# A DeltaNet scan without its product of constants into unread columns

## The diff under test

The two lines with the product of constants go; everything else is as it was.

```diff
                         m.then_inc(sems[f"u_pk{q}"], tally(f"u_pk{q}"))
-                    if what == "seed" and s_ and q == 0:
-                        pe.matmul(ps[:, 0, P:512], ident, rope_row[:, 0:512 - P], start=(q == 0), stop=True, skip_group_check=True)
                     if what == "seed":
                         pe.wait_ge(sems[f"u_start{q}"], nth(f"u_start{q}", s_ + 1))
```

## The computation

```python
def gated_delta_chunked(q, k, v, log_g, beta, state0):
    ...
    a_mat = jnp.where(strict, jnp.einsum('bhncd,bhnsd->bhncs', kb, k) * decay, 0.0)
    lhs = a_mat + jnp.eye(c_, dtype=a_mat.dtype)
    rhs = jnp.concatenate([kb * jnp.exp(g_cum)[..., None], v * beta], axis=-1)
    wu = lax.linalg.triangular_solve(lhs, rhs, left_side=True, lower=True)
    ...
    def step(s, inp):
        w_i, u_i, kt_i, gl_i, qd_i, qk_i = inp
        s_new, v_new = _delta_update(s, w_i, u_i, kt_i, gl_i)
        o_i = jnp.einsum('bhcd,bhde->bhce', qd_i, s) + jnp.einsum('bhcs,bhse->bhce', qk_i, v_new)
        return s_new, o_i
```

## Where the time went without the edit

| what | value |
|---|---|
| time, median of 3 runs | 3862.26 us (3859.83 to 3867.43) |
| profiled execution: its own time / its span | 3850.23 us / 3848.4 us |
| TensorE (PE) busy | 3624.5 us, 94% of the span |
| VectorE (DVE) / ScalarE (ACT) / GpSimd (POOL) busy | 50% / 29% / 30% |
| mean granted TensorE clock | 0.967 |
| line 1321, the product of constants | 36 instructions of 538 ns median, from 795.5 to 2973.7 us |
| from this product to the next one, first layer, at 931.57 and 955.14 us | 23.57 us |
| the same, second layer, at 2899.99 and 2927.56 us | 27.57 us |

### Profiler output for the unedited kernel

How to read it: one execution, slowest core, us unless ns; L and a number is a source line. 1 busy time by engine, 2 the same in 40 slices (tenths; PEclk the granted TensorE clock), 3 DMA queues, 4 the chain that set the end, 5 groups by cost and what they waited for, 6 DMA issues and landing times.

```text
span 3848.4 us, 79751 instructions
## 1 busy us (share of the span) xinstructions
PE 3624.5 (94%) x34326; PEld 3037.5 (79%) x34326; DVE 1905.9 (50%) x3404; ACT 1102.2 (29%) x2541; POOL 1171.4 (30%) x997
## 2 busy tenths in 40 slices
PE   6999999889899999999997999999899999999998
PEld 4778888777778888888886778888677778888886
DVE  4455555556555333333347365556455564444445
ACT  3454234345322111011114454242344231111112
POOL 1431100155205232323322331200354144434432
PEclk8999999999899999999998999999899999999998
DMA  4240000100100110101011220000100111111111
GB/s 187 88 176 25 32 23 12 56 4 4 62 22 33 35 42 33 44 33 44 33 53 55 88 110 12 23 23 23 40 4 4 56 44 55 44 44 54 44 51 58
DMA packets 30696, 180.49 MB, mean 47 GB/s; under 512 B 2624, under 2 KB 8256, under 8 KB 15168
## 3 DMA queue, kind: packets, MB, share of 16 engines
q1 hardware_dynamic: 29104, 173.53, 12.2%
q10 hardware_dynamic: 1296, 2.61, 0.2%
HBM read 167.74 MB, written 8.39 MB: 46 GB/s over the span
## 4 chain that ended last, share of the span: by engine, by line
PE 82%; DVE 8%; ACT 4%; issue 2%; POOL 1%; DMA 1%; PEld 1%; ACTq 0%; PEldq 0%; DVEq 0%; SPq 0%; POOLq 0%
PE ps L1528 40%; PE ps L870 10%; PE ps L880 7%; PE ps L903 4%; PE ps L1006 2%; PE ps L1048 2%; PE ps L1339 2%; PE ps L1348 1%; PE ps L1313 1%; PE ps L1091 1%; PE ps L1376 1%; PE ps L1409 1%; PE ps L1113 1%; PE ps L912 1%; DVE Yn L2596 1%
## 5 line engine op out<-in xcount | busy, mean ns | idle before, releaser
L1528 PE MATMUL ps<-Yn_parts,ring_parts 128*128 128x512 f32 (+1 forms) x3888 | 800.3, 367 | 2.2 <-DVE Yn_parts L2862 1.9
L1528 PEld LDWEIGHTS ps<-Yn_parts,ring_parts 128*128 128x128 f32 x3888 | 671.4, 189 | 128.0 <-DVE Yn_parts L2862 5.2
L1528 PE MATMUL ps<-temp_parts,ring_parts 128*128 128x512 f32 (+1 forms) x2560 | 729.3, 371 | 3.1 <-ACTq L2134 1.6
L3171 POOL TENSOR_TENSOR ring_parts<-ring,consts 128x2048 fp32r<-128x2048 f32 x62 | 286.2, 4617 | 1088.9 <-DMA ring<-in_ff 1088.9
L1528 PEld LDWEIGHTS ps<-temp_parts,ring_parts 128*128 128x128 f32 x2560 | 462.2, 188 | 91.0 <-DVE Hn_parts L2810 3.9
L2756 DVE SCALAR_TENSOR_TENSOR Xn<-ps,mods,Xn 128x256 f32<-128x256 f32 (+1 forms) x364 | 251.6, 691 | 555.9 <-PE ps L1528 498.2
L870 PE MATMUL ps<-ring_parts,Xn_parts 128*128 128x256 f32 x2560 | 506.2, 293 | 12.2 <-DVE Hn_parts L2340 8.9
L1528 PE MATMUL ps<-Hn_parts,ring_parts 128*128 128x512 f32 (+1 forms) x1280 | 469.5, 367 | 0.0
L2133 ACT ACTIVATE Yn<-ps 128x256 f32<-128x256 f32 (+1 forms) x160 | 88.5, 553 | 1238.2 <-PE ps L1528 1238.2
L870 PEld LDWEIGHTS ps<-ring_parts,Xn_parts 128*128 128x128 f32 x2560 | 418.7, 196 | 14.3 <-issue 9.6
L870 PE MATMUL ps<-ring_parts,Hn_parts 128*128 128x256 f32 x1280 | 367.7, 287 | 0.0
(11 more groups left out here) (356 smaller groups left out, 5449.7 us busy)
## 6 DMA issues: line engine op xcount, KB each, us to landing
ring<-in_ff SPq DMA_DIRECT2D x64, 1024.0 KB, 4.8
ring<-in_ada SPq DMA_DIRECT2D x22, 2048.0 KB, 8.5
ring<-in_halves SPq DMA_DIRECT2D x26, 1024.0 KB, 4.9
Xn<-in_x SPq DMA_DIRECT2D x2, 2560.0 KB, 10.9
Hn<-in_ada SPq DMA_DIRECT2D x2, 2048.0 KB, 20.8
Xn<-in_x SPq DMA_DIRECT2D x2, 2048.0 KB, 21.4
kept_x<-Xn SPq DMA_DIRECT2D x4, 1024.0 KB, 4.4
Xn<-kept_x SPq DMA_DIRECT2D x2, 2048.0 KB, 10.0
```

Source lines behind the costliest of these rows:

```text
L1528: m = pe.matmul(ps[:, bank, 0:hi - lo], w[a][:, k, j * P:(j + 1) * P], x[b][:, k, lo:hi], start=(k == 0 and part == 0), stop=(k == k_n - 1 ...
L3171: link(TT(by(half_hi[s]), by(half[s]), spread(ones, 1, HALF // P), ALU.mult))
```

## Measured

The kernel now needs 0.59% more time.

Without the product the kernel takes 3888.44 us (median of 8 runs, 3878.92 to 3897.11) against 3861.97 us (8 runs, 3851.30 to 3875.92): a ratio of 1.0059 with a 95% interval of 1.0042 to 1.0076. That is 26.5 us slower by the medians, for two lines less. (The ratio is not the quotient of the two medians, which would be 1.0069; by it the loss is about 23 us.)

The account below looks back on a forecast made before the run. The prediction took the scan as a chain between engines, not limited by TensorE at this spot. Four more clock falls, 16 us, against 0 to 2 us of gain gave about 3862 + 14 = 3876 us, range 3856 to 3912 us.

Parts of the forecast that it names:

- No direct gain: At the scan's seeds: the chain of waits bypasses product and seeds; gain about 0, 4.7 us if all 18 seeds lay on it.
- Falls of the clock as the price: In the 18 scan steps: without the product TensorE idles longer, so more clock falls are expected, 4.0 us each.
- four more: In the scan steps: four further falls of the granted clock at 4.0 us each, 16 us lost.
- possible gain: In the scan: 0 to 2 us gained by removing the product, set against the 16 us loss.

## Looking back

### Why the prediction was right, and which size was off

**The main cause.** In a step of the scan TensorE waits in a short gap: between the products called `b`, the last ones ahead of the seeds, and the Gram products behind the seeds. Without the product of constants it waits there for 1.54 us in place of 0.77 us in a usual step, and the granted clock falls from 2.4 to 1.2 GHz. TensorE, which is 84% of the chain of waits in the step at 928 us, then works on at half speed for 3 to 27 us. In the profiled executions the clock fell 16 times in the two scans, 15 times in this gap, in place of 4 times, none in this gap; the time at the low clock went from 33 to 160 us; the scans became 39.0 us longer and the rest of the program 0.1 us. By the medians the kernel lost 26.5 us.

That the work in this gap is the cause, and neither its being held back nor the sum of work, was shown by runs. With the product moved to the other side of the first seed, so that it holds no first seed back, the kernel took 3860.19 us (0.9994 of the kernel before). With a longer wait in place of the product it took 3888.34 us (1.0050), as after the change. With the same product in a part of the step where TensorE doesn't wait it took 3896.36 us (1.0075), and the clock fell 11 times in the gap. With a second such product in the gap the waits shrank to at most 0.4 us a step, the clock never fell there, and the kernel took 3856.93 us (0.9982). With the product in the first layer alone, that layer's scan took 206.4 us and the other 222.9 us in one execution.

**No direct gain: right.** The prediction said that the chain of waits passes over product and seeds, by way of ScalarE's exponent arguments, to the Gram products. These start 2.99 us after `b` now and started 2.98 us after it. The first seed comes 0.21 us sooner after its transpose, and the Gram products don't start sooner for it.

**Falls of the clock as the price: right in kind, too small in number.** The term was "four more" falls at 4.0 us, 16 us, less 2 us for a possible gain. In the profiled execution there were twelve more (15 new ones at the seeds, 3 fewer elsewhere), and they cost 39.0 / 12 = 3.3 us each on average. At this price the 26.5 us of the medians are some eight more falls (an estimate). So the price was nearly right, and the number too small. Four was a guess: the profile before had no fall in this gap, and the long step that the price was read from had its fall 11.6 us after `b`, in another part of the step. The predicted 14 us of loss became 26.5 us; that this is inside the range, 3856 to 3912 us, is owed to its width.

The average hides two sizes. In four of the 18 steps the clock fell at the seeds for 20 to 27 us; they took 28.8 to 31.9 us, against 23.2 to 23.7 us of the three steps without a fall there. That is some 25 of the 39.0 us (an estimate from these times).

**What could have told more.** The gap could be summed up beforehand. With the product a step waits about 0.77 us between `b` and the Gram products (0.34 + 0.43 us in the step at 931 us before the change), and the transpose that the first seed needs ends 0.51 us after the end of `b` (931.64 to 932.15 us), a wait that only the product filled. Without it a step waits 0.56 + 0.55 + 0.43 = 1.54 us, twice as much (the step at 928 us after the change), and 15 of the 18 steps saw a fall there. That is a reason to put the number of falls nearer to the number of gaps than to a few.

The Trainium skill, in "TensorE: Matmul & The Clock Gate", section "A second HAM failure mode: psum-queue depth-cycling", describes a kernel in which TensorE idles for very short times between groups of matmuls, and the clock swings between its two levels. This case's traces agree: two or three waits of 0.2 to 0.8 us in each of these gaps, and 16 falls in two scans.

### What to carry to other kernels

A product whose output nobody reads isn't free to remove: look at what TensorE would do in its place, add up the waits of that gap, and look at the granted clock of the stretch, not at TensorE's busy share, which stayed at 94% here while its busy time went up by 35.6 us with less work. In this kernel the filler work had to stand in the gap itself: with the same product 4.5 to 8 us behind `b` the clock fell 16 times all the same, and the kernel took 3896.36 us. And when TensorE's busy time grows while its instructions get fewer, compare the same instruction in the two traces (0.42 and 0.65 us for the same eight seed matmuls) before looking for a new wait.

### What the hardware did that was not expected

The way down is short, and the way back can be long. At 953 us after the change, waits of 0.21 and 0.55 us stood just before the fall, and none longer in the ten us ahead of it; the clock then stayed low to 974 us, though TensorE was busy in each of the last 19 us of it. At 875 us it fell at the seeds in the same way and was back at 902 us. Of the 16 falls eight lasted 3 to 4 us, two about 7 us and six 17 to 27 us. What decides between short and long was not tried, nor why three of the 18 steps had no fall at the seeds though they waited for as long (1.54 us in the step at 928 us).
